# Far attention sums: one column block of the PSUM bank for all pairs of heads, and one copy per unit

### Which function is being tuned?

```python
DILATED_BRANCHES = ((128, 1), (512, 4), (2048, 16))
...
    s = jnp.einsum('brcqhd,brckhd->brchqk', qb, kw).astype(jnp.float32) * (Dh ** -0.5)
    s = s + jnp.transpose(bias, (2, 0, 1))
    s = jnp.where(valid, s, NEG_INF)
    m = jnp.max(s, axis=-1, keepdims=True)
    e = jnp.exp(s - m)
    den = jnp.sum(e, axis=-1)
    o = jnp.einsum('brchqk,brckhd->brcqhd', e, vw.astype(jnp.float32))
...
```

### What does the change do?

Before, the four matmuls of a far unit's sum wrote four different blocks of 128 columns of the bank, each its own 32 rows, so a diagonal of blocks. Four copies of 32x128 took them to SBUF, two on ScalarE and two on VectorE, with a semaphore for each engine. After, all four write columns 0 to 127, each its own 32 rows, and ScalarE copies the 128x128 block with one instruction, the one that the pair units use. The semaphore of VectorE's copies and the waits on it are gone.

```diff
--- before.py
+++ after.py
@@ -1407,18 +1407,13 @@
         def slot(n):
             return n if n < HALO_FIRST else n - HALO_UNITS
 
-        def far_pair(n, p):
-
-            rows = slice(2 * p * FAR_Q, 2 * (p + 1) * FAR_Q)
-            return part[rows, slot(n), :, 2:ROW], sum_bank[n % 2][rows, p * P:(p + 1) * P].rearrange("m (e d) -> m e d", e=2)
-
         assert U == stat_units
         mid_vals_loaded = st.sem("mid_vals_loaded")
         near_vals_loaded, mask_loaded, far_vals_loaded, halo_loaded = (
             st.sem(n) for n in ("near_vals_loaded", "mask_loaded", "far_vals_loaded", "halo_loaded"))
         cleared, spread, spread_far, masked = st.sem("cleared"), st.sem("spread"), st.sem("spread_far"), st.sem("masked")
-        scored, maxed, exp_ready, turned, turned_copied, summed, summed_copied, far_copied = (
-            st.sem(n) for n in ("scored", "maxed", "exp_ready", "turned", "turned_copied", "summed", "summed_copied", "far_copied"))
+        scored, maxed, exp_ready, turned, turned_copied, summed, summed_copied = (
+            st.sem(n) for n in ("scored", "maxed", "exp_ready", "turned", "turned_copied", "summed", "summed_copied"))
         stats_ready, stored = st.sem("stats_ready"), st.sem("stored")
         side_w_hi_ready, side_squared, side_eps_added, side_rms_ready, side_rstd_ready = (
             st.sem(n) for n in ("side_w_hi_ready", "side_squared", "side_eps_added", "side_rms_ready", "side_rstd_ready"))
@@ -1488,7 +1483,6 @@
             late.load_weights(sp, 0, late.KC - late.SIDE)
             sp.wait_ge(stats_ready, 4)
             sp.wait_ge(summed_copied, U)
-            sp.wait_ge(far_copied, FAR)
             for h in range(HEADS):
                 sp.dma_start(own[2].rearrange("(q r) h d -> h q r d", r=FAR)[h], part[h * FAR_Q:(h + 1) * FAR_Q, HALO_FIRST:, h % 2]).then_inc(stored, DMA)
             stores = 2 * BLOCKS + 2 * MID + HALO + 1 + 2 * HALO * (NB - 1) + HEADS
@@ -1543,8 +1537,6 @@
                     pe.wait_ge(far_vals_loaded, DMA)
                 if n >= 2:
                     pe.wait_ge(summed_copied, n - 1)
-                if n - 2 >= FAR_FIRST:
-                    pe.wait_ge(far_copied, n - 2 - FAR_FIRST + 1)
                 last = len(pieces) - 1
                 if kind == "halo":
                     queries_of = rows // HEADS
@@ -1557,7 +1549,7 @@
                     vals = pieces[0][1]
                     for p in range(PAIRS):
                         rows_of, cols = slice(2 * p * FAR_Q, 2 * (p + 1) * FAR_Q), slice(p * P, (p + 1) * P)
-                        mm = pe.matmul(sum_bank[n % 2][rows_of, cols], expsT[:, n % 2, rows_of], vals[:, cols], start=True, stop=True)
+                        mm = pe.matmul(sum_bank[n % 2][rows_of, 0:P], expsT[:, n % 2, rows_of], vals[:, cols], start=True, stop=True)
                 else:
                     width = pieces[0][1].shape[1]
                     for i, (count, vals) in enumerate(pieces):
@@ -1602,12 +1594,6 @@
                     dve.wait_ge(summed, n - 1)
                 src, dst = (t.rearrange("p (i m) -> p i m", m=P)[0:count, 0:len(pieces), 0:rows] for t in (turn_bank[n % 3][:, 0:2 * P], expsT[:, n % 2]))
                 nc.vector.tensor_copy(dst, src).then_inc(turned_copied, 1)
-
-            def copy_far(n):
-                dve.wait_ge(summed, n + 1)
-                for p in range(2, PAIRS):
-                    ins = nc.vector.tensor_copy(*far_pair(n, p))
-                ins.then_inc(far_copied, 1)
 
             def fill_stats(first, end):
                 dve.wait_ge(exp_ready, end)
@@ -1686,8 +1672,6 @@
                     prepare(n - 1)
                 if 0 <= n - SPREAD_FROM < FAR_SPREADS:
                     spread_to_far(n - SPREAD_FROM)
-                if FAR_FIRST <= n - RING - 1 < U:
-                    copy_far(n - RING - 1)
                 if n - RING in STATS_AT:
                     end = n - RING
                     fill_stats(max([0] + [m for m in STATS_AT if m < end]), end)
@@ -1720,13 +1704,10 @@
             def copy_summed(n):
                 kind, rows, left, right, bias, pieces = units[n]
                 act.wait_ge(summed, n + 1)
-                if kind == "pair":
+                if kind != "halo":
                     ins = nc.scalar.copy(part[:, slot(n), :, 2:ROW], sum_bank[n % 2][:, 0:P].rearrange("m (e d) -> m e d", e=2))
-                elif kind == "halo":
+                else:
                     ins = nc.scalar.copy(halo_values(n - HALO_FIRST)[0:rows // HEADS, :], sum_bank[n % 2][0:rows // HEADS, :])
-                else:
-                    for p in range(2):
-                        ins = nc.scalar.copy(*far_pair(n, p))
                 ins.then_inc(summed_copied, 1)
 
             def split_weights(i):
```

### What does the profiler show before the change?

One profiled execution on the slowest core, in us unless ns is written; L12 is line 12 of the kernel. 1 busy time (PEld: TensorE's weight loads), 2 busy tenths in 40 slices (PEclk: granted clock), 3 DMA queues, 4 the chain that ended last, 5 costly groups with the idle time before them and its releaser, 6 DMA issues. The chain is left out here.

```text
span 728.4 us, 10955 instructions; the slowest of 8 cores (721.4 to 728.4 us)
## 1 busy us (share of the span) xinstructions
PE 654.4 (90%) x4067; PEld 550.1 (76%) x4067; DVE 481.5 (66%) x1085; ACT 335.7 (46%) x645; POOL 17.5 (2%) x22
## 2 busy tenths in 40 slices
PE   4979999999899599996799965978999999999993
PEld 4868888888787377885675634768999999999872
DVE  4898866878941796434873395766987877777323
ACT  5674313333253232231453587355865555665332
POOL 1000300000000000002000000000000000000000
PEclk9989999999899799999799986998999999999998
DMA  7933253614356122212960545926466655452001
GB/s 200 246 121 108 76 165 123 163 58 146 94 167 139 29 88 73 87 58 82 268 242 1 147 161 119 289 93 220 189 228 227 229 224 202 177 197 90 1 0 58
DMA packets 49739, 101.70 MB, mean 140 GB/s; under 512 B 16343, under 2 KB 23063, under 8 KB 46534
## 3 DMA queue, kind: packets, MB, share of 16 engines
q1 hardware_dynamic: 49686, 101.00, 44.1%
HBM read 92.03 MB, written 10.76 MB: 141 GB/s over the span
## 5 line engine op out<-in xcount | busy, mean ns | idle before, releaser
L92 PE MATMUL ffn_bank<-tail_x_hi,tail_up_hi 128*128 128x258 f32 x352 | 100.3, 285 | 1.4 <-PEq L63 1.4
L94 PE MATMUL ffn_bank<-tail_x_hi,tail_up_lo 128*128 128x258 f32 x352 | 100.0, 284 | 0.0
L93 PE MATMUL ffn_bank<-tail_x_lo,tail_up_hi 128*128 128x258 f32 x352 | 99.8, 284 | 0.0
L947 ACT CAST proj_x_hi<-proj_x_raw 128x512 fp32r<-128x512 f32 (+1 forms) x72 | 43.6, 605 | 99.7 <-DMA proj_x_raw<-in_x_by_residue 53.8
L1087 DVE TENSOR_TENSOR proj_x_lo<-proj_x_raw,proj_x_hi 128x512 fp32r<-128x512 f32 (+1 forms) x72 | 48.7, 680 | 50.8 <-ACT proj_x_hi L947 32.6
L92 PE MATMUL proj_bank<-proj_x_hi,proj_w_hi 128*128 128x512 f32 (+1 forms) x160 | 63.5, 397 | 17.1 <-DVE proj_x_lo L1087 9.3
L2102 DVE TENSOR_TENSOR tail_up_lo<-tail_up_lo_raw,tail_up_hi 128x2048 fp32r<-128x2048 f32 x22 | 50.4, 2290 | 31.0 <-ACT tail_up_hi L2098 31.0
L92 PEld LDWEIGHTS ffn_bank<-tail_x_hi,tail_up_hi 128*128 128x128 f32 x352 | 67.4, 192 | 2.5 <-issue 1.8
L93 PEld LDWEIGHTS ffn_bank<-tail_x_lo,tail_up_hi 128*128 128x128 f32 x352 | 67.7, 192 | 0.7
L94 PEld LDWEIGHTS ffn_bank<-tail_x_hi,tail_up_lo 128*128 128x128 f32 x352 | 67.3, 191 | 0.0
L93 PE MATMUL proj_bank<-proj_x_lo,proj_w_hi 128*128 128x512 f32 (+1 forms) x160 | 60.1, 376 | 0.0
(11 more groups left out here) (368 smaller groups left out, 1515.7 us busy)
## 6 DMA issues: line engine op xcount, KB each, us to landing
tail_up_lo_raw<-in_ffn_w_up SPq DMA_DIRECT2D x22, 1024.0 KB, 5.7
ffn_down_lo_raw<-in_ffn_w_down SPq DMA_DIRECT2D x22, 512.0 KB, 3.3
proj_x_raw<-in_x_by_residue SPq DMA_DIRECT2D x32, 256.0 KB, 3.1
proj_x_raw<-in_x_by_token SPq DMA_DIRECT2D x32, 256.0 KB, 2.6
proj_w_raw<-in_w_in SPq DMA_DIRECT2D x24, 256.0 KB, 3.3
value_rows<-proj_v_rows SPq DMA_DIRECT2D x16, 256.0 KB, 3.9
att_v_far<-value_rows SPq DMA_DIRECT2D x1, 4096.0 KB, 29.2
whole_w_out<-in_w_out SPq DMA_DIRECT2D x8, 512.0 KB, 7.4
```

The lines of the kernel that those rows point to most:

```text
L92: pe.matmul(out, left[0], right[0], start=first, stop=False)
L93: pe.matmul(out, left[0], right[1], start=False, stop=False)
L94: return pe.matmul(out, left[1], right[0], start=False, stop=last)
L947: nc.scalar.copy(x_hi[:, slot, 0:width], x_raw[:, slot, 0:width]).then_inc(x_hi_ready, 1)
```

### What were the times without the change?

| what | value |
|---|---|
| time, median of 3 | 729.6 us (729.27 to 729.98) |
| profiled execution, its own time | 730.14 us |
| span of the profiled (slowest) core | 728.4 us (all cores: 721.4 to 728.4) |
| busy over the span | PE 90%, DVE 66%, ACT 46% |
| 414 to 420 us, busy of 6 us | PE 4.86, DVE 5.45, ACT 5.52; granted clock 1.00 |
| 420 to 426 us, busy of 6 us | PE 3.62, DVE 5.71, ACT 5.38; granted clock 1.00 |
| 426 to 432 us, busy of 6 us | PE 4.12, DVE 5.73, ACT 4.66; granted clock 0.67 |
| 432 to 438 us, busy of 6 us | PE 4.40, DVE 5.55, ACT 4.64; granted clock 0.76 |

### What was expected?

VectorE was taken to bound far units with splits at 1.93 us, then ScalarE at 1.45. Savings of 3.8, 0.6 and 0.3 us make 4.7: 729.6 - 4.7 = 724.9 us, between 722.9 and 727.4.

### Faster or slower?

The edit saved 0.68% of the run time.

The changed kernel takes 725.12 us (median) against 730.95 us for the kernel before in the same set of runs; the ratio is 0.9932, with a 95% interval of 0.9912 to 0.9952. On 729.6 us that is 5.0 us faster (3.5 to 6.4), or 724.6 us. The medians take in every execution; the ratio compares the undisturbed ones alone, as in some executions of either kernel the cores of a die show a lower granted clock.

A forecast was written before the change was run, and what follows sets the result against it.

The forecast's parts named there:

- VectorE sets the pace beside the splits: Far units while side weights are split: VectorE takes 1.93 us a unit, 0.59 us of it two 32-row copies.
- ScalarE becomes the limit: Far units with a split after the change: ScalarE's 1.69 us less 0.27 is 1.42 us, 1.45 allowed with hand-overs.
- What VectorE would have left: Far units with a split, both copies taken from VectorE: about 1.93 - 0.60 = 1.33 us a unit.
- The eight units with a split: Far units beside the side-weight splits: 8 x (1.93 - 1.45) = 3.8 us saved.
- The last units: Last six far units, copies also back to back on VectorE: about 0.1 us each, 0.6 us saved.
- the last copy: After the last far sum, one copy instead of two: 0.3 us saved.
- The four matmuls into the same columns do not slow TensorE: Far sums: TensorE keeps up at about 1.0 us a unit; if matmuls paused, 0.5 us more each, about 745 us.
- Nearly all of what the far units give reaches the end: Stage end: side rows' chain and far stores shift as a whole, so nearly all of 4.7 us reaches the end.

### Why was the prediction right in its time and wrong in three of its steps?

The main cause of the measured gain is that VectorE lost its two copies per far unit. With the change in place but these two copies kept on VectorE, and a single copy of 64 rows on ScalarE, the kernel took 0.9999 of the time before (0.9969 to 1.0029); a far unit with a weight split still took VectorE 1.93 us, and ScalarE waited 0.65 us for it in each. With VectorE freed and ScalarE still making two copies, the unit took 1.69 us and the time was 0.9955 (0.9930 to 0.9980), 3.3 us less. With one copy on ScalarE, the change itself, the unit took 1.17 us and the time was 0.9932 (0.9912 to 0.9952), 5.0 us less. The intervals of the last two overlap, but the traces tell them apart: the 16 far sums took 20.4 us from first to last with two copies on ScalarE and 15.9 with one, against 22.5 before. So the merge on ScalarE shortens the far units only once VectorE is out of the way, and the new place in the PSUM bank gains nothing by itself.

The steps of the prediction, one by one:

- VectorE sets the pace beside the splits, with 1.93 us a unit: right. With its copies kept the unit stayed at 1.93 us.
- ScalarE becomes the limit with 1.42 us a unit, 1.45 with hand-overs: wrong in size; the unit took 1.17 us. ScalarE then ran without a pause, as forecast, but VectorE stood idle for only 0.1 us of 5.8, so the two are level and no run shows which of them holds the unit at 1.17 us. The term was mis-sized by taking one copy's busy time, 0.27 us, off ScalarE's unit of 1.69 us. The run with two copies of 64 rows on ScalarE shows the worth of the second copy: 1.69 against 1.17, so 0.52 us. What VectorE would have left was forecast too long in the same way: 1.93 - 0.60 = 1.33 us, and VectorE went through a unit in 1.17 us. The eight units with a split gave 8 x (1.93 - 1.17) = 6.1 us instead of 3.8.
- The last units give about 0.1 us each, 0.6 us together, and the last copy 0.3 us: too small for the units. The last five sums took 3.4 us instead of 5.2, 1.8 us less; with VectorE's copies kept they took 5.2 us. The last copy came close to its 0.3 us: on core 3 it ended 0.61 us after the start of the last matmul of the sums instead of 0.86. With the units beside the splits, the far sums became 8.0 us shorter where no load was waited for.
- The four matmuls into the same columns do not slow TensorE: right. At full clock those of one unit took 0.42 to 0.43 us both before and after. On a core of the changed kernel that waited for no load, the sums followed each other at 1.05 us before the pace settled at 1.17 us with ScalarE free of pauses; TensorE did not hold the units up at 1.17 us.
- Nearly all of what the far units give reaches the end: wrong, as far as the profiled executions tell. The far sums took 14.5 us instead of 22.5 on the cores that waited for no load, which is 8.0 us; the forecast's sum had 4.7. The time fell by 5.0 us (3.5 to 6.4). The two misses, a gain taken too small and a loss not foreseen, stood against each other. That the time came out at 725.1 us where 724.9 was predicted is therefore luck; the direction and its cause were foreseen.

Where the rest went can be told in part. In the mean of the eight cores, the first far sum to the next stage's first load took 34.0 us before and 28.6 after, 5.4 us less. The far sums lost 1.2 us of their gain to a wait for the side weights, up to 3.6 us on one core; with the splits set four units later this wait was gone but for 0.2 us on one core, and the far sums took 15.3 to 16.4 us instead of 14.5 to 18.4. The wait does not need the faster far units: with VectorE's copies kept, at the old pace, it was 1.2 us in the mean as well. The profiled execution of the kernel before had none; one execution of each kernel was profiled, so whether that was chance is not shown.

The stage also ended 3.02 us after the last step of the side rows' chain instead of 1.55, because the far stores landed late: the queue waited 3.6 to 6.3 us for them at the end of the stage, against 2.5 to 4.1 us before. The first explanation is the 2 MB of weights for the next stage that stand ahead of them in the queue. In the traces it lies in the way: before the change the last packet of these weights ended 2.1 to 4.6 us before the first far store was issued, and in the changed kernel, where the stores come sooner, 2.7 to 6.5 us after it, on every core. The stores' own last packet ended 1.6 to 1.7 us after their last issue before, and 2.3 to 5.2 us after it in the changed kernel. But it is not the whole cause: with the stores issued first the delay was 2.95 us, and with that load cut to an eighth 2.95 us too. In the two executions with the small load the delay went with the overlap of a core's stores with those of its neighbour (0 with 1, 2 with 3, and so on): 1.2 to 1.5 us for overlaps of up to 0.6 us, 2.3 to 4.8 us for 2.3 to 4.0 us. A packet of the stores took 26 to 27 ns there where the overlap was 0.6 us or less, and 59 to 66 ns on the core that stored later where it was 3 us or more. The page HBM Reference of the Trainium skill states, under Specifications (TRN2), that the two cores of a domain share its bandwidth; the pairing in these traces agrees with that. No run here shows the sharing by itself, and a core moved only 0.54 MB in 5.5 us with its stores undisturbed, so that bandwidth is what the neighbours share here is not shown. How much of the delay in the changed kernel is the load and how much the neighbour, and whether the faster kernel brings the neighbours' stores together more often, stays open, since no run set the neighbours apart. A further 0.9 us was lost in the mean in the next stage, 47.8 us against 46.9 to the first matmul of the MLP. All this is smaller than the spread of the cores' starts, so the account closes only within the interval of the time.

### What carries over to other kernels?

Find the engine whose instructions follow each other without idle time in the stretch that the change acts on, and price what leaves it from start to start, not by the busy times of the rows: overlaps of neighbours are inside those. Taking work off an engine that does not set the pace gains nothing until the one that does has been relieved, as the run with VectorE's copies kept shows: ScalarE had one copy fewer there, and the time stayed the same. Then ask what the end of the stage waits for: once the computing part is shorter, stores and their landing can be the last to finish, and a queue's order need not be the only reason.

### What was not expected of the hardware?

One copy between other work on ScalarE costs much less than its busy time. The 128x128 copy was busy 0.25 us, and the next instruction started 0.15 us after it, so 0.10 us overlapped; a single copy of 64 rows did the same (0.24 us, next start after 0.15). The page ScalarE: Activation LUTs of the Trainium skill puts the overlap of activations that follow each other at about 93 ns, in the section What ACT_TABLE_LOAD costs, and the trace agrees for these. Two copies in a row did not overlap: 0.53 us for two of 0.26 us, and the first of them started 0.21 us after the accumulator read, not 0.09. So the second copy cost 0.52 us. Why a pair does not overlap was not tried.
